# Hybrid attention layer on 8 cores: shorter search and tie steps, both attentions reordered, low key halves subtracted by VectorE

### What does this kernel compute?

```python
u = rmsnorm(x); qa, ka, va, za, qb, ckv, zb, iq, ik, iw = split(u @ w_in)
# A: 8 heads, dilated windows (128,1), (512,4), (2048,16), merged by softmax denominators
o_a = dilated_mixture(rope(qa), rope(ka), va)
y_a = rmsnorm(o_a * silu(za))
# B: an indexer picks 256 keys for each query
index = sum_h(iw[h] * relu(iq[h] . ik[s]))          # causal
sel = top_k(index, 256)
kb = rope(ckv @ w_uk)                              # one key for 8 heads
o_b = softmax(qb . kb[sel]) @ ckv[sel] @ w_uv
y_b = rmsnorm(o_b * silu(zb))
out = rmsnorm(x + concat(y_a, y_b) @ w_out)
```

### What was edited?

The search keeps the candidate in one word: `flip` is worked out once and each step takes three instructions, not four. The tie steps are five, not seven, and give the mask without the causal pass. The low halves of A's keys are subtracted by VectorE straight from PSUM, between tie steps and masks; ScalarE's raw copies and GpSimd's subtractions are gone. Scores 12 and 13 move into B's first group, some scores and masks of A and B change places, B's rows are normalised by four tensor_scalar operations a group and inside B's loop, and `pt` lies in the high weights' old place. The core of the diff:

```diff
+OUT = 2.0 ** 100
...
-SCORES_J = {0: 14, 1: 15}
+SCORES_J = {0: 12, 1: 13, 2: 14, 3: 15}
 OUT1_J = 5
...
         (("kb", 0), "A"), (("kb", 1), "A"), (("kbT", 0), "V"), (("kbT", 1), "V"), (("qa",), "V")]
-USES += [(("K", p, n), "A") for p in range(HA // 2) for n in range(2)]
+USES += [(("K", p, n), "V") for p in range(HA // 2) for n in range(2)]
 USES += [(("qb", 0), "V"), (("qb", 1), "V")]
...
         sm_a = [at("sm_a01", [P, 2, NKA], F32, W0 + 24 * K), at("sm_a23", [P, 2, NKA], F32, U + 24 * K)]
-        pt = at("pt", [P, 2, NKA], F32, U + 32 * K)
+        pt = [at("pt0", [P, NKA], F32, W0), at("pt1", [P, NKA], F32, W0 + 12 * K)]
         phi = at("phi", [P, NPB, WIDTH], F32R, U + 32 * K)
...
-            for p in range(HA // 2):
-                for n, cols in enumerate((slice(0, 512), slice(512, NKA))):
-                    pool.wait_ge(s_fa, freed(USE_AT[("K", p, n)])[0])
-                    g.tensor_tensor(klo[:, p, cols], kraw[:, cols], khi[:, p, cols].bitcast(F32), ALU.subtract)\
-                        .then_inc(s_keylow, 1)
             lows(C_OUT0)
...
                 elif k == 0 and c == C_OUT1:
-                    act.wait_ge(s_sc, HA)
+                    act.wait_ge(s_pv, HA)
                     act.wait_ge(s_tr, USE_AT[("P", HA - 1, 1)] + 1)
...
                     name = ("K", p, n)
-                    src = tbank(name)[:, 0:cols.stop - cols.start]
-                    act.wait_ge(s_tr, USE_AT[name] + 1)
-                    a.activation(khi[:, p, cols], src, ACT.Copy)
-                    if p >= 1:
-                        act.wait_ge(s_keylow, 2 * (p - 1) + n + 1)
-                    bank_copy(name, kraw[:, cols], src)
+                    part_high(name, (khi[:, p, cols], tbank(name)[:, 0:cols.stop - cols.start]))
...
             w_high(out0 + 1)
+            exps(6)
             p_copy(4)
-            exps(6)
+            exps(7)
             p_copy(5)
-            exps(7)
             w_high(out0 + 2)
+            exps(8)
             p_copy(6)
-            exps(8)
             w_high(out0 + 3)
+            exps(9)
             p_copy(7)
-            exps(9)
             w_high(out0 + 4)
             exps(10)
+            exps(11)
             w_high(out0 + 5)
-            exps(11)
-            exps(12)
-            exps(13)
...
                 n = T * gr + j
-                if n == 0:
-                    act.wait_ge(s_pv, HA)
                 if n >= NPB:
...
-                if p == 0:
-                    pe.wait_ge(s_fv, freed(USE_AT[("qa",)])[1])
-                else:
+                if p:
                     pe.wait_ge(s_mk, 2 * p)
-                pe.wait_ge(s_keylow, 2 * (p + 1))
+                pe.wait_ge(s_fv, freed(USE_AT[("K", p, 1)])[1])
                 lanes = (slice(0, HD), slice(HD, P))
...
             p_turn(3)
+            pair_scores(3)
             values(2)
-            pair_scores(3)
             p_turn(4)
             values(3)
+            scores(8)
             p_turn(5)
             values(4)
-            scores(8)
+            scores(9)
             p_turn(6)
             values(5)
-            scores(9)
+            scores(10)
             p_turn(7)
+            scores(11)
             values(6)
-            scores(10)
             values(7)
-            scores(11)
-            scores(12)
-            scores(13)
...
             step(count(0.0))
-            v.tensor_scalar(neg[:, :], cnt[:, :], float(TOPK), None, ALU.is_lt)
             step(v.tensor_scalar(negi[:, :], cnt[:, :], float(TOPK), None, ALU.is_lt))
-            step(v.tensor_scalar(sgn[:, :], negi[:, :], 31, None, ALU.logical_shift_left))
-            step(v.tensor_tensor(cand[:, :], sgn[:, :], bit[:, 0:1], ALU.bitwise_or))
+            step(v.tensor_scalar(below[:, :], negi[:, :], 31, 31, ALU.logical_shift_left, ALU.arith_shift_right))
+            v.scalar_tensor_tensor(flip[:, 0:30], bit[:, 0:30], below[:, 0:1], bit[:, 1:31],
+                                   ALU.bitwise_and, ALU.bitwise_xor)
+            v.tensor_tensor(flip[:, 30:31], bit[:, 30:31], below[:, 0:1], ALU.bitwise_and)
+            step(v.tensor_scalar(cand[:, :], below[:, :], 31, bit[:, 0:1], ALU.logical_shift_left, ALU.bitwise_or))
             for b in range(31):
...
-                last = b == 30
-                v.tensor_scalar(mag[:, :], cand[:, :], sgn[:, :] if last else bit[:, b + 1:b + 2], None,
-                                ALU.bitwise_xor)
                 step(count(candf))
-                step(v.tensor_scalar(acc[:, :], cnt[:, :], float(TOPK), neg[:, 0:1], ALU.is_lt, ALU.not_equal))
-                step(v.tensor_scalar((mag if last else cand)[:, :], acc[:, :], bit[:, 31 + b:32 + b], mag[:, 0:1],
-                                     ALU.logical_shift_left, ALU.bitwise_xor))
+                step(v.tensor_scalar(drop[:, :], cnt[:, :], float(TOPK), float(2 ** (30 - b)), ALU.is_lt, ALU.mult))
+                step(v.tensor_scalar(cand[:, :], cand[:, :], drop[:, 0:1], flip[:, b:b + 1],
+                                     ALU.bitwise_xor, ALU.bitwise_xor))
                 for name in DUTY_AT.get(b, ()):
                     duty(name)
-            step(v.tensor_tensor(mag[:, :], mag[:, :], negi[:, :], ALU.add))
-            step(v.tensor_tensor(cand[:, :], mag[:, :], sgn[:, :], ALU.bitwise_or))
+            step(v.tensor_tensor(cand[:, :], cand[:, :], negi[:, :], ALU.add))
+
+            step(v.tensor_scalar(candf, candf, -BIG / 2, None, ALU.max))
...
                 if n == 0:
-                    step(v.tensor_scalar(hits[:, :], s, candf, None, ALU.is_gt, ALU.add, accum_out=cnt[:, 0:1]))
-                    step(v.tensor_scalar(need[:, :], cnt[:, :], -1.0, float(TOPK), ALU.mult, ALU.add))
+                    step(v.tensor_scalar(hits[:, :], s, candf, None, ALU.is_le, ALU.add, accum_out=cnt[:, 0:1]))
+                    v.tensor_scalar(need[:, :], cnt[:, :], float(TOPK - SEQ), OUT, ALU.add, ALU.mult)
                 elif n == 1:
-                    step(v.tensor_scalar(eq[:, :], s, candf, None, ALU.is_equal))
+                    step(v.tensor_scalar(eq[:, :], s, candf, OUT, ALU.is_equal, ALU.mult))
                 elif n == 2:
...
                     step(v.scalar_tensor_tensor(eq[:, :], rank[:, :], need[:, 0:1], eq[:, :], ALU.is_le, ALU.mult))
-                elif n == 4:
-                    step(v.scalar_tensor_tensor(s, s, candf, eq[:, :], ALU.is_gt, ALU.add))
-                elif n == 5:
-                    step(v.tensor_scalar(s, s, BIG, -BIG, ALU.mult, ALU.add))
                 else:
-                    step(v.tensor_tensor(s, s, caus[:, :], ALU.min))
+
+                    step(v.scalar_tensor_tensor(s, hits[:, :], -OUT, eq[:, :], ALU.mult, ALU.add))
...
+            def key_low(p):
+                for n, cols in enumerate((slice(0, 512), slice(512, NKA))):
+                    name = ("K", p, n)
+                    part_low(name, (klo[:, p, cols], tbank(name)[:, 0:cols.stop - cols.start], khi[:, p, cols]))
+
             for n in range(3):
                 tie_step(n)
+            key_low(0)
+            tie_step(3)
+            key_low(1)
+            tie_step(4)
+            key_low(2)
             dve.wait_ge(s_strip, 16)
...
             mask(6)
+            mask(7)
             p_copy(4)
-            mask(7)
+            mask(8)
+            p_copy(5)
             normalise_a(0)
-            p_copy(5)
-            mask(8)
+            mask(9)
             p_copy(6)
-            mask(9)
+            mask(10)
             p_copy(7)
-            mask(10)
             mask(11)
-            mask(12)
-            normalise_a(1)
-            mask(13)
...
                 heads = slice(HA + GH * gr, HA + GH * (gr + 1))
-                cols = slice(GH * gr * HD, GH * (gr + 1) * HD)
                 dve.wait_ge(s_ex, HA + GH * (gr + 1))
...
-                step(v.tensor_tensor(zb[:, cols].rearrange("p (h d) -> p h d", d=HD),
-                                     zb[:, cols].rearrange("p (h d) -> p h d", d=HD),
-                                     rden[:, heads].unsqueeze(2).to_broadcast([P, GH, HD]), ALU.mult))
+                for n in range(GH):
+                    d = zb[:, (GH * gr + n) * HD:(GH * gr + n + 1) * HD]
+                    ins = v.tensor_scalar(d, d, rden[:, HA + GH * gr + n:HA + GH * gr + n + 1], None, ALU.mult)
+                step(ins)
...
                     y_low(("ya",), 0, 4)
+                if j == 0:
+                    normalise_a(1)
                 if j in SCORES_J:
                     mask(SCORES_J[j])
-            normalise_b(0)
-            normalise_b(1)
+                if j in (4, 6):
+                    normalise_b((j - 4) // 2)
             y_mean(0)
```

More of the change, by code:

```diff
@@ L136 @@
 DUTY_AT = {9: [("clo",)], 20: [("kbT", 0), ("kbT", 1)], 26: [("qa",)]}
-TIE_STEPS = 7
+TIE_STEPS = 5
 def hybrid_layer(nc, xt, xrows, wfirst, wkeys, wrest, cols, pos, bits, strip_in, caus_in, g_kv_in, g_ik_in,
@@ L183, in hybrid_layer @@
         bit = sb("bit", [P, 62], I32)
```

(25 more changed lines are left out.)

### What does the profiler show before the change?

The page is one execution under the profiler, slowest core; times in us unless marked ns, Lnnn a source line. Parts: engine busy times, 40 slices in busy tenths (PEclk is TensorE's granted clock), DMA queues, the critical chain, the costliest instruction groups (busy, mean ns, idle before and its releaser), DMA issues.

```text
span 221.3 us, 3359 instructions; the slowest of 8 cores (217.7 to 221.3 us)
## 1 busy us (share of the span) xinstructions
PE 197.2 (89%) x1122; PEld 168.5 (76%) x1122; DVE 165.5 (75%) x373; ACT 134.3 (61%) x279; POOL 115.8 (52%) x136
## 2 busy tenths in 40 slices
PE   0399999999999999989999999789999969989980
PEld 0399999998888779668788888569999637778760
DVE  4379997773789999999999999945465875754442
ACT  2589997366683867254545158715776778934232
POOL 2224440649456999999999286400424202992010
PEclk9999999999999999999999999958999999999998
DMA  5998996603610463785706500000142200540002
GB/s 86 229 340 263 284 279 206 188 6 120 208 54 0 141 173 119 189 261 158 221 17 196 170 1 1 3 0 0 48 148 91 95 0 3 141 143 3 0 1 95
DMA packets 13681, 25.91 MB, mean 117 GB/s; under 512 B 2272, under 2 KB 3424, under 8 KB 13664
## 3 DMA queue, kind: packets, MB, share of 16 engines
q1 hardware_dynamic: 13664, 25.70, 38.9%
HBM read 25.17 MB, written 0.52 MB: 116 GB/s over the span
## 4 chain that ended last, share of the span: by engine, by line
PE 42%; DVE 41%; issue 5%; ACT 5%; DMA 3%; SPq 1%; POOLq 0%; POOL 0%; DVEq 0%
DVE hits L1343 17%; PE psum L850 8%; PE psum L852 7%; PE psum L851 7%; PE psum L845 5%; PE psum L1044 5%; DVE cand L1371 4%; DVE acc L1370 3%; DMA xraw<-xt 3%; DVE mag L1367 3%; PE psum L1010 2%; DVE sm L1407 2%; ACT sm L714 1%; DVE zb L1489 1%; ACT whi L555 1%
## 5 line engine op out<-in xcount | busy, mean ns | idle before, releaser
L432 POOL TENSOR_TENSOR wlo<-wraw,whi 128x512 fp32r<-128x512 f32 x56 | 72.0, 1314 | 46.6 <-ACT whi L555 44.7
L850 PE MATMUL psum<-whi,uhi 128*128 128x512 f32 (+1 forms) x128 | 50.8, 397 | 1.5 <-POOL wlo L432 1.5
L852 PE MATMUL psum<-whi,ulo 128*128 128x512 f32 (+1 forms) x128 | 49.0, 383 | 0.0
L851 PE MATMUL psum<-wlo,uhi 128*128 128x512 f32 (+1 forms) x128 | 49.0, 382 | 0.0
L555 ACT ACTIVATE whi<-wraw 128x512 fp32r<-128x512 f32 (+1 forms) x62 | 36.4, 624 | 11.0 <-DMA wraw<-wrest 11.0
L1343 DVE TENSOR_SCALAR_CACHE_REDUCE hits<-score,cand 128x1024 uint8<-128x1024 f32 x31 | 39.4, 1271 | 0.0
L850 PEld LDWEIGHTS psum<-whi,uhi 128*128 128x128 f32 x128 | 24.2, 189 | 8.0 <-POOL wlo L432 4.4
L852 PEld LDWEIGHTS psum<-whi,ulo 128*128 128x128 f32 x128 | 24.2, 189 | 4.1
L851 PEld LDWEIGHTS psum<-wlo,uhi 128*128 128x128 f32 x128 | 24.3, 190 | 3.3
L474 POOL TENSOR_TENSOR flo<-fraw,fhi 128x516 fp32r<-128x516 f32 x8 | 10.5, 1311 | 20.3 <-ACT fhi L592 20.3
L1185 DVE TENSOR_TENSOR plo<-psum,phi 128x512 fp32r<-128x512 f32 x16 | 10.8, 690 | 9.7 <-PE psum L852 5.7
(11 more groups left out here) (232 smaller groups left out, 447.4 us busy)
## 6 DMA issues: line engine op xcount, KB each, us to landing
wraw<-wrest SPq DMA_DIRECT2D x56, 256.0 KB, 3.4
xraw<-xt SPq DMA_DIRECT2D x7, 512.0 KB, 7.2
fraw<-wfirst SPq DMA_DIRECT2D x8, 258.0 KB, 6.1
wraw<-wkeys SPq DMA_DIRECT2D x6, 224.0 KB, 5.5
xraw<-xt SPq DMA_DIRECT2D x2, 256.0 KB, 5.6
caus<-caus SPq DMA_DIRECT2D x1, 512.0 KB, 5.4
h<-xrows SPq DMA_DIRECT2D x1, 512.0 KB, 4.4
fgain<-fgain SPq DMA_DIRECT2D x1, 512.0 KB, 5.3
```

The lines of the kernel that those rows point to most:

```text
L432: g.tensor_tensor(split_of(c, 1)[:, k, 0:CHUNK_W[c]], raw, hi, ALU.subtract).then_inc(s_wlo, 1)
L850: te.matmul(dst, xh, wh, start=first, stop=False, **kw)
L851: te.matmul(dst, xh, wl, start=False, stop=False, **kw)
L852: return te.matmul(dst, xl, wh, start=False, stop=last, **kw)
```

### How long did it take before?

| | us |
|---|---|
| three runs | 221.91, 222.27, 222.33 |
| the profiled execution: its time, its span | 223.48, 221.3 |
| spans of the eight cores | 217.7 to 221.3 |
| busy: TensorE, VectorE, ScalarE, GpSimd | 197.2, 165.5, 134.3, 115.8 |
| chain of waits by engine: TensorE, VectorE | 42%, 41% |
| search on VectorE, first count to last bit | 63.0 to 130.9 |
| tie steps and the first two masks behind it | 131.3 to 144.1 |
| TensorE: last projection unit ends | 142.5 |
| granted clock of TensorE, 135 to 150 us | 0.82 |

### Faster or slower?

Run time went up by 1.2%.

| | us |
|---|---|
| predicted | 219.7 (217.0 to 222.8) |
| before, median of 10 runs | 222.3 |
| after, median of 9 runs (lowest, highest) | 225.08 (223.8, 226.21) |
| ratio after to before, 95% interval | 1.0124 (1.0100 to 1.0149) |
| profiled execution after: its time, its span | 223.05, 221.1 |

The kernel became 1.2% slower, though every engine is a little less busy. The profiled execution was the fastest of the changed kernel and that of the kernel before (223.48) lay above its median, so the two spans hardly differ; the stages are therefore compared inside the traces.

A forecast was written before the change was run, and what follows sets the result against it. It took VectorE's 31-step search, with TensorE almost unpaused beside it, as the bound. 222.3 - 0 (first probability turn) - 1.6 (second attention) - 1.0 (normalisation) = 219.7 us, range 217.0 to 222.8.

The forecast's parts named there:

- The search gets 5.9 us shorter, less a wait for ScalarE's rounded keys, and ends at 126.5.: VectorE's 31 steps save 0.13 us (`mag`) and 0.06 (`acc`) each; step 20 waits for keys, so about 4.6 us earlier.
- TensorE stands still about 2.7 us at the second pair of keys, and the first probabilities are turned at 145 as before.: Key subtractions behind search and tie passes: first done about 132.5, TensorE wants the second pair at 129.69; gain 0.
- It loses clock in that wait as it did at 145.: TensorE's wait of some 2.7 us at the second pair of keys was to lose clock; no separate size given.
- B's first tile is turned at about 172.5, not 174.53.: Second attention: two scores moved behind values(7) bring its first turn forward; partly paid back in gaps, leaving 1.6 us gain.
- The normalisation, spread out and cheaper, removes the 1.01 us wait at 194.54.: TensorE's wait at 194.54 in the second attention was to go, a gain of 1.0 us.
- The strongest way to slower: Key stall longer than the removed one, second attention with four masks among its subtractions gains nothing: 223.6 us; slower overall 0.17.

### Why was the prediction wrong?

The main cause of the measured outcome: the change normalises B's gate rows by four operations of 64 columns a group instead of one of 256, and does it while GpSimd subtracts the low halves of the output weights in one series of 1.24 us instructions. Each VectorE operation that fell into that series took about as long as one instruction of GpSimd: 4.63 us for the four of the second group, and 1.27 for the last of the first group, whose other three had needed 0.58 together ahead of the series. The rows that TensorE needs next stand behind them, so it waited 1.80 and 2.15 us and ran at half clock (1.2 GHz) for a time behind each wait (a granted clock of 0.81 from 181 to 199 us). With one operation a group and all else as changed the kernel took 219.53 us, not 225.08: the rest of the change is worth 2.5 us (ratio 0.9888), and the four operations cost 5.2. With the four kept and GpSimd held back until they were over, 219.27; with the four put into the kernel before and nothing else changed, it took 226.27 instead of 222.4.

Point by point:

- *The search gets 5.9 us shorter, less a wait for ScalarE's rounded keys, and ends at 126.5.* Right in kind: a step went from 2.01 to 1.82 us (5.9 us over 31), the wait for the keys was 0.94 us, and the last bit was set at 125.9. The forecast's own numbers do not quite meet: 130.9 less its 4.6 is 126.3, and it left 1.3 us for a wait that its rows put at up to 1.8.
- *TensorE stands still about 2.7 us at the second pair of keys, and the first probabilities are turned at 145 as before.* Right, the wait somewhat too long: it waited 2.00 us, and the turn came at 145.06 against 144.97. The search's 5.0 us bought nothing directly at this point.
- *It loses clock in that wait as it did at 145.* Wrong, and this was luck. Before, the wait of 2.49 us was followed by half clock (from 145 to 150 us a granted clock of 0.50 on the profiled core, 0.66 to 0.77 on six others, 1.00 on one); after, the clock stayed at 1.00 on all eight cores from 128 to 152 us. With one operation a group, two cores of eight lost it at the keys (0.84 and 0.79 from 128 to 136 us), and the slowest core of that run was one of them.
- *B's first tile is turned at about 172.5, not 174.53.* Too cautious: it was turned at 169.18. About 3.2 us of the 5.3 are the half clock that fell away on the profiled core (an estimate from 0.50 from 145 to 150 us and 0.66 from 150 to 152, against 1.00), about 1.8 the eight matmuls of two scores, 0.23 us each, that moved behind this point. So most of the surplus over the forecast is the clock, which it had not counted. The two scores were paid back wholly in that stage's gaps, not partly: four waits for VectorE's rows, 2.6 us together before, were gone, and by the eighth tile the lead was 6.1 us.
- *The normalisation, spread out and cheaper, removes the 1.01 us wait at 194.54.* This step failed, and alone carried the sum to the wrong side: where the forecast had a gain of 1.0 us, the four operations cost 5.2 us against one at the same place. Four tensor_scalar were taken as less work than one broadcast tensor_tensor, and by themselves they are little (0.74 us a group with GpSimd silent). But the two operations before had taken 1.47 and 1.19 us for 256 columns, where a product of the same width, `oa` by `za`, both in SBUF, took 0.42 in the same trace with GpSimd idle: about 0.8 to 1.0 us of each was already time lost beside GpSimd, once per operation. The prediction did not look at what GpSimd did beside them and gave the four operations no price; the change pays that toll up to four times a group. That the kernel with one operation a group came out at 219.53 us, close to the forecast of 219.7, is partly luck: the gain in clock was not in the sum, and of the waits that it took for removed 0.99 and 0.66 us stayed.
- *The strongest way to slower: a longer stall in the keys, and nothing gained in B, 223.6 us.* The direction was right, the mechanism was not: the keys stalled less than forecast, and B had gained 6.1 us by its eighth tile before it lost nearly all of it.

The Trainium skill, "GPSIMD Engine Reference", section Key points, says that GpSimd shares its SBUF interfaces with VectorE and lists as contending VectorE's instructions in a 2-port mode or with two inputs in SBUF. The runs agree in kind: tensor_tensor with both inputs in SBUF suffered (4.72 us a group), while the subtractions that read one input from PSUM kept 0.69 us inside GpSimd's series. tensor_scalar suffered alike (4.63); that it ran in a 2-port mode no row shows.

The loss of 5.2 us against the kernel with one operation a group has two parts. On the profiled cores TensorE's two waits are 3.95 us where they were 1.65, 2.3 more. The clock adds about 3.4 us, an estimate from 0.81 against 1.00 over 18 us. The split comes from single profiles and does not close to better than a microsecond; only the sum was measured by an edit. The spans of these two cores, 221.1 and 218.6 us, differ by less, as the one with one operation had lost clock at the keys; the medians of the eight cores, 220.4 and 215.75, differ by 4.65. The clock also fits the net loss, which the two profiles do not show: in the other executions of the changed kernel the slowest core had a mean granted clock of 0.963 to 0.976, in seven of the kernel before 0.977 to 0.988.

### What carries over to other kernels?

Before one VectorE operation is split into several, look at what GpSimd does in the same stretch: beside a series of long GpSimd instructions an operation with its operands in SBUF cost about one of those instructions here, even with 64 columns. A row that takes three times what the same shape takes elsewhere in the same trace is a sign that the toll is already paid; count operations, not columns. If the small operations can't be merged, let GpSimd start after them where its work has slack: 3.9 us of delay cost nothing here.

### What did the runs show of the hardware?

- The wait ends with GpSimd's instruction, not with its series: in the changed kernel the first group's fourth operation ended at 183.18 and GpSimd's instruction at 183.13; the next group took 4.63 us for four operations against GpSimd's 1.24 us each (7.42 us for six). When the kernel before had the four operations, they cost 3.88 us inside the series and 0.74 behind it.
- An input in PSUM escaped the wait. In the changed kernel two products of the same width followed each other beside one instruction of GpSimd, and again with GpSimd idle; the durations are the same within 0.01 us on all eight cores. The product with both inputs in SBUF took 1.12 us there, not 0.43, and ended 0.28 us behind GpSimd's instruction:

```profile
160.87 1.29 POOL L429 TENSOR_TENSOR wlo<-wraw,whi 128x512 fp32r<-128x512 f32 x1 [4.16 <-ACT whi L547]
...
160.87 0.42 DVE L1400 TENSOR_TENSOR oa<-psum,rden 128x256 f32<-128x256 f32 x1
161.32 1.12 DVE L1402 TENSOR_TENSOR oa<-oa,za 128x256 f32<-128x256 f32 x1
...
171.31 0.42 DVE L1400 TENSOR_TENSOR oa<-psum,rden 128x256 f32<-128x256 f32 x1
171.77 0.43 DVE L1402 TENSOR_TENSOR oa<-oa,za 128x256 f32<-128x256 f32 x1
```

- GpSimd suffered little in turn, and only beside wide operations: six of its subtractions took 7.42 us beside the narrow operations, 7.52 when the normalisation was over before they began, 7.69 beside one operation of 256 columns and 7.89 beside two (in the kernel before).
- A wait of TensorE of about 2 us did not always cost clock. At the keys it waited 1.7 to 2.0 us and stayed at 2.4 GHz on all eight cores of the changed kernel's profile. With one operation a group the clock fell there on two of eight, behind 2.4 and 2.0 us, and stayed on another behind 2.2. Behind the wait of 1.80 us ahead of the ninth tile of B the changed kernel fell to 1.2 GHz on seven of eight cores. What decides between them stays open.
